# Earlier norm, an early output product of six heads, and remainders on another engine in a chain of eight blocks

**Profile.** One profiled execution on the slowest core, in us unless ns is written; L12 is line 12 of the kernel. 1 busy time (PEld: TensorE's weight loads), 2 busy tenths in 40 slices (PEclk: granted clock), 3 DMA queues, 4 the chain that ended last, 5 costly groups with the idle time before them and its releaser, 6 DMA issues.

```text
span 3974.1 us, 40661 instructions
## 1 busy us (share of the span) xinstructions
PE 3571.7 (90%) x16514; PEld 2862.6 (72%) x16514; DVE 2130.1 (54%) x3122; ACT 1506.2 (38%) x2136; POOL 1071.3 (27%) x331
## 2 busy tenths in 40 slices
PE   5888689996999987999999989999798888999998
PEld 4777578885777776888776777787575556777886
DVE  4776643336668675774665247543527984222113
ACT  3555432223656663222345232223432322333222
POOL 0000024431222122434323433433230011343442
PEclk9989799998999998999999999999898998999999
DMA  3111022222222322332210224322120011222221
GB/s 117 54 43 53 22 74 96 96 88 81 90 91 87 99 80 80 139 126 106 81 54 32 86 99 155 132 106 85 64 73 28 15 38 43 96 96 85 96 96 64
DMA packets 56393, 322.16 MB, mean 81 GB/s; under 512 B 5600, under 2 KB 7824, under 8 KB 21264
## 3 DMA queue, kind: packets, MB, share of 16 engines
q1 hardware_dynamic: 56208, 319.58, 22.4%
HBM read 315.22 MB, written 4.34 MB: 80 GB/s over the span
## 4 chain that ended last, share of the span: by engine, by line
PE 69%; DVE 18%; ACT 10%; issue 3%; DMA 0%; DVEq 0%; POOL 0%; SPq 0%; ACTq 0%
PE banks L535 10%; PE banks L536 10%; PE banks L537 10%; PE banks L556 9%; PE banks L557 9%; PE banks L558 9%; DVE c_acc L3063 3%; ACT m_EW L300 2%; ACT w_hi L300 1%; ACT work L300 1%; DVE w_lo L514 1%; ACT L295 1%; DVE work L644 1%; DVE ff_mod_sums L1254 1%; ACT gla_ex L300 1%
## 5 line engine op out<-in xcount | busy, mean ns | idle before, releaser
L514 POOL TENSOR_TENSOR w_lo<-stage,w_hi 128x2048 fp32r<-128x2048 f32 (+1 forms) x213 | 925.1, 4344 | 2332.6 <-ACT w_hi L300 2332.6
L556 PE MATMUL banks<-u_hi,w_hi 128*128 128x512 f32 x1728 | 683.9, 396 | 45.3 <-DVE u_lo L592 33.3
L557 PE MATMUL banks<-u_lo,w_hi 128*128 128x512 f32 x1728 | 678.6, 393 | 0.0
L558 PE MATMUL banks<-u_hi,w_lo 128*128 128x512 f32 x1728 | 678.0, 392 | 0.0
L300 ACT ACTIVATE w_hi<-stage 128x2048 fp32r<-128x2048 f32 (+2 forms) x267 | 485.0, 1818 | 501.0 <-PE banks L537 367.6
L535 PE MATMUL banks<-u_hi,w_hi 128*128 128x512 f32 x1160 | 469.0, 404 | 7.6 <-DVE u_lo L592 6.5
L536 PE MATMUL banks<-u_lo,w_hi 128*128 128x512 f32 x1160 | 457.2, 394 | 0.0
L537 PE MATMUL banks<-u_hi,w_lo 128*128 128x512 f32 x1160 | 456.8, 394 | 0.0
L556 PEld LDWEIGHTS banks<-u_hi,w_hi 128*128 128x128 f32 x1728 | 328.8, 190 | 125.1 <-issue 57.1
L557 PEld LDWEIGHTS banks<-u_lo,w_hi 128*128 128x128 f32 x1728 | 328.9, 190 | 68.9 <-issue 0.8
L558 PEld LDWEIGHTS banks<-u_hi,w_lo 128*128 128x128 f32 x1728 | 328.2, 190 | 69.7
(11 more groups left out here) (393 smaller groups left out, 5852.1 us busy)
## 6 DMA issues: line engine op xcount, KB each, us to landing
stage<-weights SPq DMA_DIRECT2D x247, 1024.0 KB, 4.8
m_decayed<-running_sums SPq DMA_DIRECT2D x32, 512.0 KB, 5.4
ff_mod_w<-mod_weights SPq DMA_DIRECT2D x13, 1024.0 KB, 6.8
ffn_mod_w<-mod_weights SPq DMA_DIRECT2D x11, 1024.0 KB, 7.0
stage<-weights SPq DMA_DIRECT2D x10, 256.0 KB, 3.0
stage<-weights SPq DMA_DIRECT2D x8, 288.0 KB, 3.0
x<-x_t SPq DMA_DIRECT2D x1, 2048.0 KB, 8.9
x_saved<-x SPq DMA_DIRECT2D x1, 2048.0 KB, 8.0
```

The lines of the kernel that those rows point to most:

```text
L514: q.e.tensor_tensor(K.w_lo[:, b, 0:n], K.stage[:, st, 0:n], K.w_hi[:, b, 0:n].bitcast(F32), SUB).then_inc(*K.inc(name, s))
L556: pe.e.matmul(dst[j], hi, X.hi[:, k, :], start=k == 0, stop=False)
L557: pe.e.matmul(dst[j], hi, X.lo[:, k, :], start=False, stop=False)
L558: m = pe.e.matmul(dst[j], lo, X.hi[:, k, :], start=False, stop=k == w.kt - 1)
```

**Starting point.**

| of the profiled execution | |
|---|---|
| its own time / span | 3975.44 us / 3974.1 us |
| PE, DVE, ACT, POOL busy | 3571.7 (90%), 2130.1, 1506.2, 1071.3 us |
| remainders, POOL (L514, 128x2048) | x213, mean 4344 ns |
| remainders, DVE (L514, 128x2048) | x54, mean 2411 ns |
| weights' high parts, ACT (L300) | x267, mean 1818 ns |
| PE in 520 to 530 us | 10.00 us busy, 45 matmuls, granted clock 1.00 |
| PE in 450 to 490 us | 23.06 us busy, granted clock 0.50 to 0.86 |
| DVE in 450 to 490 us | 28.74 us busy |
| ACT copies of 128x512 in this mixer (L300) | mean 614 ns |
| last DVE instruction ends | 3966.71 us |

**Computes.**

```python
u = rmsnorm(h, norm1_w[i])
h = h + hgrn2_mixer(u, ...)                  # the first mixer, 8 heads
...
o = rmsnorm(o, norm_w) * jax.nn.silu(heads(g))
return o.reshape(bsz, seq, HG_DIM) @ w_out   # 1024 x 1024
...
h = h + conv_glu(rmsnorm(h, norm2_w[i]), ...)
...
return rms_norm(x, g_final)                  # the last step of all
```

**Patch.**

- The load of x is cut in two, the first half ahead of the vectors; the engines wait for what they need. The squares and sums of the first norm come first, then the split of weight 0, the norm, the split of weights 1 and 2, and the bounds of the gates. One SiLU on ScalarE goes behind the first mixer.
- The output product of the first mixer is cut into heads 0 to 5, whose slots are interleaved with the last head (`early`, in place of the projection that the last head lacks), and heads 6 and 7 (one slot) after it. Each part is added to x by itself.
- The remainders of the four MLPs' slots are taken on VectorE.
- The result is stored in four pieces of two tiles, each as soon as it is scaled.

```diff
-        plan.append((("gla_out", c), DT, [("a_w_out", 0, 0, c, 256)]))
+        plan.append((("gla_out", c), GLA_EARLY, [("a_w_out", 0, 0, c, 256)]))
+    plan.append((("gla_last",), DT - GLA_EARLY, [("a_w_out", 0, GLA_EARLY * P, 0, D)]))
...
-    def loaded(self):
-        return self.sem("constants_loaded"), 4 * 16
+    def loaded(self, what):
+
+        return self.sem(what + "_loaded"), 2 * 16 if what == "constants" else 16
...
 def by_vector(K, s):
-    dt, last = K.slot_of(("m_dt",)), K.slot_of(("m_out", GROUPS - 1))
-    return s < 24 or dt + LEAD < s <= last
+    return s < K.slot_of(("b2_w_k",)) or K.slot_of(("ff2", 0)) + LEAD < s < K.slot_of(("b2_pe",)) or s > K.slot_of(
+        ("ffn3", 0)) + LEAD
...
-def gla_heads(attend, project, finish):
+def gla_heads(attend, project, finish, early):
     run(project(0))
     for h in range(1, HG_HEADS + 1):
-        in_order(GLA_ORDER[h % 2], a=attend(h - 1), p=project(h) if h < HG_HEADS else iter(()),
+        in_order(GLA_ORDER[h % 2], a=attend(h - 1), p=project(h) if h < HG_HEADS else early(),
                  f=finish(h - 2) if h > 1 else iter(()))
     run(finish(HG_HEADS - 1))
+
+
+def last_heads(K):
+    return Split("gla_last", K.U.hi[:, GLA_EARLY:DT, :], K.U.lo[:, GLA_EARLY:DT, :])
...
+    def early():
+        yield
+        for k in range(DT):
+            if k % 2 == 0:
+                w = K.use(pe, ("gla_out", k * P))
+            feature(K, pe, ("gout", 0, k), w, k % 2 * P, U, ["gla_out"], held=True)
+            if k % 2:
+                K.spent(w, ("gout", 0, k))
+            yield
+            K.give(("gout", 0, k))
+
+    gla_heads(attend, project, finish, early)
+    w, last = K.use(pe, ("gla_last",)), last_heads(K)
+    for k in range(DT):
+        feature(K, pe, ("gout", 1, k), w, k * P, last, ["gla_last"])
+    K.spent(w, ("gout", 1, DT - 1))
...
+    for i in range(1, DT):
+        add_square(K, ve, "gla", i)
+    weights_vector(K, ve, last=0)
+    norm_vector(K, ve, "gla", K.U, x_tiles(K), lambda k: K.column("norm1", k), added=DT)
+    weights_vector(K, ve)
+    ve.wait_ge(*K.loaded("constants"))
...
-    weights_vector(K, ve)
-    norm_vector(K, ve, "gla", K.U, x_tiles(K), lambda k: K.column("norm1", k))
...
+    def early():
+        for h in range(GLA_EARLY):
+            split_vector(K, ve, "gla_out", h, K.U.hi[:, h, :], K.U.lo[:, h, :], G["o"][:, h, :])
+        yield
+        for k in range(DT):
+            if k % 2 == 0:
+                weights_vector(K, ve, ("gla_out", k * P))
+            yield
+            add_to_x(K, ve, k, ("gout", 0, k))
+
+    gla_heads(attend, project, finish, early)
+    last = last_heads(K)
+    for h in range(GLA_EARLY, HG_HEADS):
+        split_vector(K, ve, "gla_last", h - GLA_EARLY, last.hi[:, h - GLA_EARLY, :], last.lo[:, h - GLA_EARLY, :],
+                     G["o"][:, h, :])
+    weights_vector(K, ve, ("gla_last",))
+    for k in range(DT):
+        add_to_x(K, ve, k, ("gout", 1, k))
+        if k >= 2:
+            add_square(K, ve, "ffn0", k - 1)
...
+    squares_scalar(K, ac, "gla", x_tiles(K), lambda i: K.loaded("x_first" if i < 4 else "x_second"))
+    weights_scalar(K, ac, last=0)
+    norm_scalar(K, ac, "gla", K.U, x_tiles(K), None, None, squared=DT)
+    weights_scalar(K, ac)
     ac.wait_ge(*K.at("gla_bounds", "in"))
     act(G["lbe"][:, :, :], G["lbe"][:, :, :], ACT.Exp).then_inc(*K.inc("gla_bounds_exp", "all"))
-    weights_scalar(K, ac)
-    norm_scalar(K, ac, "gla", K.U, x_tiles(K), lambda i: K.loaded(), None)
...
+    def early():
+        ac.wait_ge(*K.filled(K.told(("final", "gla"))))
+        for h in range(GLA_EARLY):
+            ac.wait_ge(*K.emptied(("go", h)))
+            split_scalar(K, ac, "gla_out", h, K.U.hi[:, h, :], G["o"][:, h, :])
+        yield
+        for k in range(DT):
+            if k % 2 == 0:
+                weights_scalar(K, ac, ("gla_out", k * P))
+            yield
+
+    gla_heads(attend, project, finish, early)
+    for h in range(GLA_EARLY, HG_HEADS):
         ac.wait_ge(*K.emptied(("go", h)))
-        split_scalar(K, ac, "gla_out", h, K.U.hi[:, h, :], G["o"][:, h, :])
-    for c0 in range(0, D, 256):
-        weights_scalar(K, ac, ("gla_out", c0))
+        split_scalar(K, ac, "gla_last", h - GLA_EARLY, last_heads(K).hi[:, h - GLA_EARLY, :], G["o"][:, h, :])
+    weights_scalar(K, ac, ("gla_last",))
...
+                weights_vector(K, ve, (tag, t))
...
+                if k % (SLOT // n // P) == 0:
+                    weights_vector(K, ve, (tag + "_out", t0, k * P))
...
+    gla_scalar(K, ac)
     ac.activation(K.silu_c[:, :, :], K.column("c_c", 0, 16).rearrange("p (k o) -> p k o", k=DT), ACT.Silu).then_inc(
         *K.inc("silu_c", "all"))
-    gla_scalar(K, ac)
...
-    for dst, src in ((K.x[:, :, :], K.ins["x_t"].rearrange("(k p) t -> p k t", p=P)), (K.vec[:, :], K.ins["vectors"]),
-                     (K.cf[:, :, :], K.ins["const_f"]), (K.levels[:, :, :], K.ins["const_levels"])):
+    x_t = K.ins["x_t"].rearrange("(k p) t -> p k t", p=P)
+    sp.e.dma_start(K.x[:, 0:4, :], x_t[:, 0:4, :]).then_inc(K.sem("x_first_loaded"), 16)
+    sp.e.dma_start(K.vec[:, :], K.ins["vectors"]).then_inc(K.sem("vectors_loaded"), 16)
+    sp.e.dma_start(K.x[:, 4:8, :], x_t[:, 4:8, :]).then_inc(K.sem("x_second_loaded"), 16)
+    weights_sync(K, sp)
+    for dst, src in ((K.cf[:, :, :], K.ins["const_f"]), (K.levels[:, :, :], K.ins["const_levels"])):
...
-    sp.wait_ge(*K.at("x_final", ("final3", DT - 1)))
-    sp.e.dma_start(K.out.rearrange("(k p) t -> p k t", p=P), K.x[:, :, :]).then_inc(K.sem("result_stored"), 16)
-    sp.e.wait_ge(K.sem("result_stored"), 16)
+    out = K.out.rearrange("(k p) t -> p k t", p=P)
+    for k in range(0, DT, 2):
+        sp.wait_ge(*K.at("x_final", ("final3", k + 1)))
+        sp.e.dma_start(out[:, k:k + 2, :], K.x[:, k:k + 2, :]).then_inc(K.sem("result_stored"), 16)
+    sp.e.wait_ge(K.sem("result_stored"), 4 * 16)
```

More of the change, by code:

```diff
@@ L26 @@
 LEAD = 2
+GLA_EARLY = 6
 N_MOD = 3
@@ L480, in weights_sync, with weights_scalar @@
             K.sem(f"stage{s % N_STAGE}_filled"), 16)
-def weights_scalar(K, ac, key=None):
-    last = LEAD if key is None else K.turn_of("ac", key) + LEAD
+def weights_scalar(K, ac, key=None, last=LEAD):
+    if key is not None:
+        last = K.turn_of("ac", key) + LEAD
     for s in range(K.n_ahead["ac"], min(last + 1, len(K.plan))):
@@ L499, in weights_pool, with weights_vector @@
             weights_low(K, po, s)
-def weights_vector(K, ve, key=None):
-    last = LEAD if key is None else K.turn_of("ve", key) + LEAD
+def weights_vector(K, ve, key=None, last=LEAD):
+    if key is not None:
+        last = K.turn_of("ve", key) + LEAD
     for s in range(K.n_ahead["ve"], min(last + 1, len(K.plan))):
@@ L693, in norm_scalar @@
 def norm_scalar(K, ac, tag, X, tiles, ready, free, n=T, c0=0, shift=None, banks=None, squared=0):
-    squares_scalar(K, ac, tag, tiles, ready, n, squared)
+    if squared < len(tiles):
+        squares_scalar(K, ac, tag, tiles, ready, n, squared)
     root_scalar(K, ac, tag, n)
@@ L812, in gla_tensor @@
     squares_tensor(K, pe, "gla", DT)
+    pe.wait_ge(*K.loaded("constants"))
     def project(h):
@@ L913, in finish @@
         yield
-    gla_heads(attend, project, finish)
-    for c0 in range(0, D, 256):
-        w = K.use(pe, ("gla_out", c0))
-        feature_pair(K, pe, [("gout", c0 // P + j) for j in range(2)], w, U, ["gla_out"])
-        K.spent(w, ("gout", c0 // P + 1))
+    def early():
[13 more added lines that the diff above has]
+    K.spent(w, ("gout", 1, DT - 1))
     K.leave(pe, "pe", "gla")
@@ L942, in gla_vector @@
     step(tt(lbs[:, 2, :], lbe[:, 0, :], lbs[:, 1, :], MUL))
-    step(ts(lbs[:, 3, :], lbs[:, 2, :], -1.0, 1.0, MUL, ADD))
+    ts(lbs[:, 3, :], lbs[:, 2, :], -1.0, 1.0, MUL, ADD).then_inc(*K.inc("gla_bounds", "out"))
+    ve.wait_ge(*K.at("gla_bounds", "out"))
     two_norms_vector(K, ve)
@@ L1113, in logs @@
             ac.wait_ge(*K.emptied(("g" + d, h)))
+            ac.wait_ge(*K.at("gla_bounds", "out"))
             act(log, log, ACT.Ln, scale=lb1, bias=lb0).then_inc(*K.inc("gla_log", (d, h)))
@@ L1182, in finish @@
         yield
-    gla_heads(attend, project, finish)
-    ac.wait_ge(*K.filled(K.told(("final", "gla"))))
-    for h in range(HG_HEADS):
+    def early():
[10 more added lines that the diff above has]
+    for h in range(GLA_EARLY, HG_HEADS):
         ac.wait_ge(*K.emptied(("go", h)))
-        split_scalar(K, ac, "gla_out", h, K.U.hi[:, h, :], G["o"][:, h, :])
-    for c0 in range(0, D, 256):
-        weights_scalar(K, ac, ("gla_out", c0))
+        split_scalar(K, ac, "gla_last", h - GLA_EARLY, last_heads(K).hi[:, h - GLA_EARLY, :], G["o"][:, h, :])
+    weights_scalar(K, ac, ("gla_last",))
     K.leave(ac, "ac", "gla")
@@ L1202, in gla_pool @@
         weights_pool(K, po, ("gla_out", c0))
+    weights_pool(K, po, ("gla_last",))
     K.leave(po, "po", "gla")
@@ L1213, in gla_sync @@
         weights_sync(K, sp, ("gla_out", c0))
```

(21 more changed lines are left out.)

**Outcome.** Faster: a run takes 1.1% less time than it did.

The kernel after the change takes 3932.64 us (3931.86 to 3933.95, 4 runs) against 3976.16 us before it (3975.47 to 3976.54, 4 runs): 43.5 us less, a ratio of 0.9891 with a 95% interval from 0.9874 to 0.9908.

The account below looks back on a forecast made before the run. TensorE is busy 90% of the span, so time was to come from the edges where it stands idle: 20.5 + 9 + 4 + 3.7, less 2, is 35 us won, so 3941 us, range 3928 to 3955.

Parts of the forecast that it names:

- Start, 20.5 us forecast: Kernel start: squares after half of x and the vectors, so the norm's root at 19.5 to 20 instead of 40.27 us.
- First mixer's end, 9 us forecast: First mixer's end: four of eight early outputs inside the last head, delayed about 8 us; ending at 534 instead of 543.
- Remainders on VectorE, "nothing directly" and 4 us over the norms: MLPs: TensorE names no wait for remainders, so moving them wins nothing directly; norms' sums without GpSimd beside them win 4 us.
- The strongest other way: Some 125 more VectorE remainders each keep TensorE waiting 0.4 us: 50 us lost, 3991 us; chance of slower 0.02.
- 2 us lost ahead of the second mixer's softplus: Second mixer: more VectorE work ahead of the softplus that TensorE awaits, costing 2 us.
- Store, 3.7 us forecast: Kernel end: the last 512 KB piece takes about 3.7 us, where the one-piece store lasts 7.4; 3.7 us off.

**Why the prediction was right, and which of its terms were off.**

The prediction was 3941 us, with 35 us won; 43.5 were won. **The main cause is the start: 20.4 of the 41.4 us between the two profiled executions**, seen in the mean of the first norm, which comes at 15.70 us instead of 36.14. With the start alone changed the kernel took 3958.83 us against 3976.16. Next come the remainders moved from GpSimd to VectorE (about 15 us) and the early output product (about 8).

- **Start, 20.5 us forecast: right.** The step was that squares, sums and norm no longer stand behind two more weights and the gates' bounds. With x loaded in one piece and everything waiting for four loads, but in the new order, the norm's mean came at 21.38 us: 5.7 us of the 20.4 were lost and 14.7 stayed. So "x first, with finer waits" is the smaller part, and the order of work on ScalarE and VectorE the larger.
- **First mixer's end, 9 us forecast: 9.6 measured, of which 8.3 are left with the MLPs' remainders on GpSimd, by parts that were both off.** The prediction let four of the eight early outputs run inside the last head and four after it. Six ran inside, since the last head goes by the first of the two strings of letters in `GLA_ORDER`. The head was delayed by 17 us instead of 8 (its output ends at 487.3 instead of 490.0 us, where the kernel with the start alone changed is 19.7 us earlier), and 8.2 us of outputs remained instead of 16. That the two errors cancel is luck. With the six heads' outputs moved behind the last head's norm that stretch took 11.0 us longer, so the overlap is what wins there.
- **Remainders on VectorE, "nothing directly" and 4 us over the norms: mis-sized, they are worth about 15 us.** The prediction looked for TensorE waiting for remainders and found none. It saw that one sum of a norm took 3.93 us beside a GpSimd remainder, but looked for the like in the norms alone, and these gave little: TensorE's waits for their sums, without the first norm's, fell from 30.0 to 28.3 us. The price was booked elsewhere: a VectorE instruction with two inputs in SBUF, the on-chip memory, that begins during a GpSimd remainder stands still until it ends (4.61 us instead of 0.50), and TensorE's waits then bear the name of that instruction. In the third MLP VectorE's sums for the last block's modulation fell from 1087 to 485 ns on the mean, TensorE's wait for them from 12.7 to 3.1 us, and the stage from 389.15 to 378.14. With the MLPs' remainders back on GpSimd the sums were at 1087 ns again and that MLP took 388.95 us, the second mixer 621.46 instead of 618.33, and the first mixer and first MLP together 1.7 us more: 15.6 us in all. With the remainders left on VectorE, and subtractions on GpSimd beside them whose output nothing reads, the sums rose to 905 ns and that MLP to 383.04 us, so the standstill costs time by itself.
- **The strongest other way, 125 remainders that hold up VectorE and so TensorE, in the MLPs with modulation sums above all: it came out the other way round.** In the third MLP 66.4 us of remainders were added to VectorE and 54.8 us of standstill fell away. In the second, which has such sums too, 47.0 us of standstill fell away and the stage did not change (383.36 and 383.41 us), since TensorE had not waited for them; no MLP became longer by over 0.1 us.
- **2 us lost ahead of the second mixer's softplus: wrong in sign.** TensorE's wait there fell from 17.8 to 15.5 us, and the mixer became 2.8 us shorter: a remainder of VectorE that took 4.91 us beside one of GpSimd's is gone.
- **Store, 3.7 us forecast: 4.3 measured.** 512 KB landed in 2.9 us where the line through the other sizes gave 3.7.
- **Left out: the granted clock.** The last mixer's attention and what follows it, untouched, took 651.9 us after the change and 644.6 before (granted clock, as a share of TensorE's full clock, 0.90 and 0.96 instead of 0.92 and 0.98). These 7.4 us come off the gain, and why the clock fell stays open; between the two profiled executions all other stages together won 48.8 us, 14 more than the 35 forecast.

So the range of 3928 to 3955 us held by luck, because two errors stood against each other. The remainders were forecast at 2 us (4 won, 2 lost) and are worth about 15, and the clock took 7 back; without that loss the kernel would have taken about 3925 us (an estimate: 3932.6 less 7.4), below the range.

**What to carry to other kernels.**

Where a profile names no wait for GpSimd's results, look at VectorE's instructions with two SBUF inputs all the same: a maximum far above the median of one form (4.7 against 0.49 us here), beside a GpSimd instruction, can be a cost of GpSimd under another name. It is one only where another engine waits for that instruction: 54.8 us of such standstills went with 11.0 us of time in one MLP, 47.0 us with none in another. At a kernel's start, list what each in-order engine has ahead of the first work that feeds the matmuls; putting that first was worth 14.7 us here, and cutting the load in two, with a wait for each part alone, 5.7. Judge a change of a few microseconds in a long kernel by the stage that it touches, and not by the end alone: a stage far behind it gave or took up to 17 us at another granted clock.

**What the runs showed of the hardware that was not expected.**

- A VectorE sum of 128x256 with two SBUF inputs that began 0.18 us into a GpSimd subtraction of 128x2048 did not slow down but stood still and ended 0.29 us behind it: 4.61 us, against 0.49. Of 13 sums that were already running when a subtraction began, none was held. In three pieces of 128x704 the subtractions held three sums each time, for 1.46 us each. A VectorE instruction with one tensor input can be held too: in the second MLP of the kernel before, three products of a tensor of 128x256 with a column of scalars that began inside a subtraction took 4.66 to 4.72 us, against 0.35. An addition of 128x512 with one operand in the TensorE banks ran in its usual 0.69 us beside such a subtraction. The Trainium skill, "GPSIMD Engine Reference", section "Performance versus the Vector engine", gives 4497 ns on GpSimd and 2293 on VectorE for an addition of 2048 fp32 elements; the subtractions of 128x2048 here took 4.61 us in the median on GpSimd (4.50 to 5.51; the 4.34 of the table before mixes in smaller ones), and 2.29 on VectorE, so the traces agree within 3%.
- The same 2066 matmuls of the last mixer's attention took 524.3, 528.8, 524.3, 541.5, 528.5, 524.6 and 527.8 us in seven kernels that are alike within it, at granted clocks from 0.92 down to 0.87. Within that stretch TensorE waits again and again for the softmax on VectorE (29.1 us in 19 waits after the change). Where the clock fell differed; what decides it stays open.
